# A run of up to four visits on one load of an expert's weights, in place of three

## The chip, the cores and the metric

The program runs on the 8 cores of one Trainium2 chip. Each core takes one of the 8 batch rows, holds all weights in its own inputs, and never waits for another core. The metric is the device time of the slowest core, in microseconds (us). The cores run one program, but on different tokens, so their routers make different tables and their times differ.

## What is computed

Two layers over 2048 tokens of width 1024 (and 256 context tokens, which the first layer updates and the second only reads). Layer 0 mixes by a chunked gated MLP, layer 1 by windowed attention. Each layer ends in a mixture of 16 experts, of which every token takes two:

```
s = sigmoid(h @ w_router)                       # 16 scores
best group of 4 experts, in it the two best; w = s / sum of the two
out = sum over e of gates[e] * ((silu(h @ w_gate[e]) * (h @ w_up[e])) @ w_down[e])
w_gate, w_up: 1024 x 512,  w_down: 512 x 1024, for each expert and layer
```

The mixture covers 2304 tokens in layer 0 (context and tokens) and 2048 in layer 1. The last step is a normalisation of the sum.

## The kernel before

Stages follow each other on a core: the gated MLP (`stage_stream`), the mixture of layer 0 (`stage_moe(C, 0)`), the projections, the attention, the mixture of layer 1 (`stage_moe(C, 1)`), and `stage_finish`. The change is in the two mixtures.

**Visits.** `route` (line 822 on, VectorE) counts each expert's tokens and cuts them into blocks of 128. One block of one expert is a *visit*. The visits are in the order of the experts. Layer 0 has room for 51 visits, layer 1 for 47 (`VIS`); those behind the last real one are run on expert 0, and no token reads what they give. For one visit TensorE does 8 matmuls of 512 columns for the gate, 4 transposes of the previous visit's product, 8 for up, 8 transposes of the token rows of the next visit but one, and 8 for down: `gate(v+1)`, `a_transposes(v)`, `up(v+1)`, `row_transposes(v+2)`, `down(v)`, in that order, written out by hand. ScalarE and VectorE do the silu, the product and the copies; SP stores each visit's result (`yd<-pcu_ysb`, 512 KB) from one of two buffers.

**Slots.** An expert's weights are 12288 bf16 values for each of 128 partitions (`EW`), 8192 for gate and up (`GU`), the rest for down. SBUF has `S` = 6 slots for them and one more for expert 0, which is kept loaded. Weights are loaded for *runs*: `route` cuts an expert's visits into runs of at most `RUN` (the constants of the table at column 381 are its multiples, and `r2` takes it off), and all visits of a run read the slot with the number of its first visit modulo 6. TensorE takes the slot's address from a register.

**Loads.** GpSimd issues them as indirect DMAs, two for every visit: `load(v, E.w_gu, ...)` and `load(v, E.w_down, ...)`, line 1055. The row numbers for visit v stand in `lidx`. Where v begins a run of another expert than 0 they are the expert's rows, and elsewhere they are out of bounds, and nothing is moved. In layer 0 the source is the f32 input, cast on the way; in layer 1 a bf16 copy made earlier. The same engine issues the gather of the visit's 128 token rows (`pc_ring<-h2d`, line 1074). Its order for each v is: gather for v, gate and up weights of v, down weights of v-1. These are the waits that set when they go out:

```
if v >= S:
    e.wait_ge(E.up_mm.sem, E.up_mm.at((layer, v - S + RUN - 1)))      # ahead of the gather and the gate/up load of v
if v >= RING:
    e.wait_ge(E.row_tr.sem, E.row_tr.at((layer, v - RING)))
...
if v >= S:
    e.wait_ge(E.down_mm.sem, E.down_mm.at((layer, v - S + RUN - 1, 1)))   # ahead of the down load of v
```

The slot of v was last read by the run that began at v-6, whose last visit can be v-6+RUN-1. With RUN = 3 that is v-4. The two loads and the gather share one DMA queue. TensorE waits for the landing of visit v's own gate and up load ahead of `gate(v)`, for the rows ahead of `row_transposes(v)` and for the down load ahead of `down(v)`.

Of the kernel before, what the change touches and what calls it, by code (L numbers as in the profile page):

```python
# [779 lines left out]
VIS = {0: 51, 1: 47}  # L780
S = 6
KEPT = 1
RUN = 3
RING = 4
EW = 12288
GU = 8192
# [6 lines left out]
def moe_consts():  # L793
# [9 lines left out]
    tab[:, 347:365] = np.arange(18)  # L803
    tab[:, 381:387] = RUN * np.arange(1, 7)
    tab[:, 387:397] = S * np.arange(1, 11)
# [16 lines left out]
def route(C, e, Q, layer, T, t0, gates_ready, table_mm, rank_mm, loads, tables):  # L822
# [5 lines left out]
    def step(inst, key):  # L828
        C.dve_step.up(inst, (tag, key))
        e.wait_ge(C.dve_step.sem, C.dve_step.at((tag, key)))  # L830
# [79 lines left out]
    step(e.tensor_reduce(out=run, in_=ve[:, :, 0:6], axis=AX.X, op=ALU.add), "r1")  # L910
    step(e.scalar_tensor_tensor(out=q2, in0=run, scalar=-float(RUN), in1=q2, op0=ALU.mult, op1=ALU.add), "r2")
    step(e.tensor_tensor(out=run, in0=iv, in1=q2, op=ALU.subtract), "rs")
# [78 lines left out]
def stage_moe(C, layer):  # L991
# [46 lines left out]
    with nc.Block() as block:  # L1038
# [11 lines left out]
        def _(e):  # L1050
# [3 lines left out]
            def load(v, ev, src, a, b):  # L1054
                ev[v % S].landed(e.indirect_dma_start(
                    out=slot_cols(wall, v % S)[:, a:b], out_offset=None, in_=src,
                    in_offset=bass.IndirectOffsetOnAxis(ap=Q.lidx[:, v:v + 1], axis=0),
                    bounds_check=w_rows, oob_is_err=False), (layer, v))

            def down_weights(v):  # L1060
                if v >= S:
                    e.wait_ge(E.down_mm.sem, E.down_mm.at((layer, v - S + RUN - 1, 1)))
                load(v, E.w_down, wdn, GU, EW)
# [5 lines left out]
            for v in range(nv):  # L1069
                if v >= S:  # L1070
                    e.wait_ge(E.up_mm.sem, E.up_mm.at((layer, v - S + RUN - 1)))
                if v >= RING:
# [1016 lines left out]
```

## Time and profile before

| | us |
|---|---|
| median of 3 runs | 2587.31 (2586.26 to 2593.98) |
| the profiled execution, its own time | 2587.92 |
| its span, slowest core (core 3) | 2586.3 |
| spans of the 8 cores | 2520.6 to 2586.3 |
| TensorE busy on core 3 | 1662.9 (64%) |
| mixture of layer 0, core 3 | about 776 to 1313 |
| mixture of layer 1, core 3 | about 2129 to 2465 |

The profile is of one execution. Busy times of an engine are the union of its instructions; a busy share of the DMA engines is the mean over the core's 16. Times in the trace are counted from the first instruction of the core. A line such as L1116 is a line of the kernel; all matmuls on expert weights carry L1116, the row transposes L1125, the transposes of the product L1152.

### The profile page before, as it was taken

The page shows a single profiled execution, that of the slowest core. Times are in us where ns is not written, and L with a number is a line of the kernel's source. Part 1 is how long each engine was busy: PE and PEld are TensorE (multiplying, and loading weights), DVE is VectorE, ACT ScalarE, POOL GpSimd, SP SyncE. Part 2 cuts the span into 40 slices and gives each one's busy share as a digit, 9 for nine tenths or more (in the row PEclk, how much of TensorE's full clock was granted, in tenths as well). Part 3 has the DMA queues.
Part 4 walks back from the last instruction along what each step waited for, and adds up shares of the span by engine and source line. Part 5 has one row for each costly group of instructions (what it writes and reads, how often), then busy time and mean ns, then how long its engine had stood idle before and what let it go on. Part 6 is the DMA issues. An engine that isn't in the chain of part 4 may idle for free. (4 is left out here: it accounts for less than half of the span.)

```text
span 2586.3 us, 36629 instructions; the slowest of 8 cores (2520.6 to 2586.3 us)
## 1 busy us (share of the span) xinstructions
PE 1662.9 (64%) x11104; PEld 932.3 (36%) x11104; DVE 857.5 (33%) x1534; ACT 828.6 (32%) x1357; POOL 653.9 (25%) x625
## 2 busy tenths in 40 slices
PE   2657889888717657464824565785858518887900
PEld 1424555554313323232413454343424314443500
DVE  1103434444471111111214676122313262222358
ACT  2313444443102112111214442463626302332323
POOL 2020000111004322222345542011101104443367
PEclk9877998999758888877966787686868758998955
DMA  9995665555608999999576441999992107999578
GB/s 179 161 143 118 136 134 127 127 111 114 159 21 172 189 194 198 192 187 196 135 185 222 153 141 47 181 125 136 140 135 67 61 21 249 311 304 315 149 257 303
DMA packets 117249, 420.06 MB, mean 162 GB/s; under 512 B 32080, under 2 KB 33872, under 8 KB 106192
## 3 DMA queue, kind: packets, MB, share of 16 engines
q0 software_dynamic: 72432, 266.61, 55.7%
q1 hardware_dynamic: 44640, 151.10, 16.5%
q8 instruction: 109, 1.79, 0.3%
q14 instruction: 68, 0.56, 0.1%
HBM read 782.46 MB, written 142.15 MB: 357 GB/s over the span
## 5 line engine op out<-in xcount | busy, mean ns | idle before, releaser
L1116 PE MATMUL ps<-pc_wall,pcv_hTv 128*128 x1568 | 411.9, 411 | 159.7 <-DMA pc_wall<-wgu,pc_lidx 140.4
L1116 PEld LDWEIGHTS ps<-pc_wall,pcv_hTv 128*128 128x128 bf16 x1568 | 158.8, 104 | 354.2 <-issue 231.2
L1074 POOL DMA_INDIRECT pc_ring<-h2d,pc_gid x98 | 94.4, 963 | 540.6 <-PE ps L1125 365.8
L1116 PE MATMUL ps<-pc_wall,pcv_AT 128*128 x784 | 193.5, 391 | 25.8 <-DVE pcv_AT L1231 22.1
L1832 ACT ACTIVATE pe_PT<-ps 128x512 bf16<-128x512 f32 x312 | 163.9, 601 | 125.7 <-PE ps L1726 125.2
L1192 ACT ACTIVATE pcv_hTv<-ps 128x1024 bf16<-128x1024 bf16 x98 | 100.4, 1024 | 296.7 <-PE ps L1125 292.3
L1237 DVE COPY pcu_ysb<-ps 128x512 f32<-128x512 f32 x98 | 67.8, 692 | 279.2 <-DMA yd<-pcu_ysb 146.8
L1198 ACT ACTIVATE pcv_sg<-ps 128x512 bf16<-128x512 f32 x98 | 58.5, 597 | 308.7 <-PE ps L1116 257.5
L389 POOL DMA_DIRECT2D pb_wa<-ada_w x40 | 22.4, 560 | 511.6 <-PE ps L437 348.1
L486 PE MATMUL ps<-pb_hTg,pb_win 128*128 128x256 bf16 x1152 | 136.0, 281 | 19.4 <-DMA pb_win<-a_w_in 11.6
L520 PE MATMUL ps<-pb_wout,pb_prodT 128*128 128x512 bf16 x576 | 136.7, 398 | 16.5 <-DVE pb_tmp L701 16.5
L1677 POOL TENSOR_TENSOR pe_xb<-pe_xb,pe_tmpf 128x1024 f32<-128x1024 f32 x16 | 43.0, 2685 | 397.3 <-DVE pe_tmpf L1861 397.3
L489 PE MATMUL ps<-pb_win,pb_hTg 128*128 128x512 bf16 x576 | 131.6, 390 | 12.6 <-DMA pb_win<-a_w_in 12.6
L1782 PE MATMUL ps<-pd_v,pe_PT 128*128 128x65 bf16 x1248 | 96.8, 206 | 62.6 <-DVE pe_otok L1891 60.2
L1231 DVE COPY pcv_AT<-ps 128x512 bf16<-128x512 bf16 x98 | 41.5, 423 | 269.5 <-PE ps L1152 230.8
L486 PEld LDWEIGHTS ps<-pb_hTg,pb_win 128*128 128x128 bf16 x1152 | 114.5, 101 | 39.3 <-issue 22.9
L1224 DVE TENSOR_TENSOR pcv_A<-ps,pcv_sg 128x512 bf16<-128x512 f32 x98 | 67.8, 691 | 152.2 <-PE ps L1116 106.3
L1726 PE MATMUL ps<-pd_qT,pd_kT 64*128 64x256 bf16 x624 | 93.6, 321 | 30.9 <-ACT pe_PT L1832 14.3
L1116 PEld LDWEIGHTS ps<-pc_wall,pcv_AT 128*128 128x128 bf16 x784 | 75.6, 100 | 101.1 <-issue 36.4
L1782 PEld LDWEIGHTS ps<-pd_v,pe_PT 128*128 128x128 bf16 x1248 | 76.7, 104 | 86.2 <-issue 69.4
L1211 ACT ACTIVATE pcu_ysb<-ps 128x512 f32<-128x512 f32 x98 | 58.3, 594 | 148.2 <-DMA yd<-pcu_ysb 130.6
L1531 PE MATMUL ps<-pd_hTg,pd_wq 128*128 128x256 bf16 x800 | 96.8, 277 | 0.0
(252 smaller groups left out, 2683.3 us busy)
## 6 DMA issues: line engine op xcount, KB each, us to landing
yd<-pcu_ysb SPq DMA_DIRECT2D x98, 512.0 KB
pb_wa<-ada_w POOLq DMA_DIRECT2D x40, 512.0 KB, 5.5
wgu_bf<-wgu POOLq DMA_DIRECT2D x9, 2048.0 KB, 88.5
wgu_bf<-wgu POOLq DMA_DIRECT2D x16, 768.0 KB, 9.5
xd<-pb_xr SPq DMA_DIRECT2D x18, 512.0 KB, 3.8
pd_xb<-xd SPq DMA_DIRECT2D x18, 512.0 KB
wdn_bf<-wdn POOLq DMA_DIRECT2D x9, 1024.0 KB, 100.4
pb_xin<-x SPq DMA_DIRECT2D x16, 512.0 KB, 5.0
```

What stands on the lines that cost most here:

```text
L486: m = e.matmul(out[:, q * 256:(q + 1) * 256], w_in[:, c, k, j * 128:(j + 1) * 128], hTg[:, k, :], start=(k == 0), stop=(k == 7))
L489: m = e.matmul(out[:, :], hTg[:, k, x[3] * 128:(x[3] + 1) * 128], w_in[:, c, k, :], start=(k == 0), stop=(k == 7))
L520: m = e.matmul(C.ps[6 + half][:, :], prodT[n % 2][:, j, :], w_out[:, j, half * 512:(half + 1) * 512], start=(j == 0), stop=(j == 15))
L1074: E.rows_in[v % RING].landed(e.indirect_dma_start(out=ring[:, v % RING, :], out_offset=None, in_=C.h2d, in_offset=bass.IndirectOffsetOnAxi ...
L1116: return e.add_instruction(mybir.InstMatmult(name=nc.get_next_instruction_name(), engine=mybir.EngineType.PE, ins=[rhs, e.lower_ap(lhsT, f ...
L1192: E.hT_done.up(e.activation(out=hTv[v % 2][:], in_=ps_bf16(C, 4)[:, :], func=AF.Copy), (layer, v))
L1224: E.a_done.up(e.tensor_tensor(out=A[v % 2][:], in0=C.ps[2 * (v % 2) + 1][:, :], in1=sg[v % 2][:], op=ALU.mult), (layer, v))
L1237: E.y_dve.up(e.tensor_copy(out=ysb[v % 2][:, 512:1024], in_=C.ps[7][:, :]), (layer, v))
L1531: m = e.matmul(C.ps[2 + r % 3][:, q * 256:(q + 1) * 256], wq[:, k, 2 * w[1] + q, :], h[:, k, :], start=(k == 0), stop=(k == 7))
L1726: m = e.matmul(C.ps[bank][:, col:col + 256].rearrange("p (c n) -> p c n", c=2), C.kT[p, hk, kc:kc + 128], C.qT[p, 2 * hk:2 * hk + 2, i * 1 ...
L1782: m = e.matmul(C.ps[5][:, slot * 65:(slot + 1) * 65], PT[g % 2][:, bank, col:col + 128], C.v_sb[:, vt, hk, :], start=(bi == 0), stop=(bi = ...
L1832: p_done.up(e.activation(out=PT[g % 2][:, bank, :], in_=C.ps[bank][:, :], func=AF.Exp, scale=0.125), (g, bank))
```

## The change

`RUN` becomes 4. By that `route` cuts an expert's visits into runs of at most four, so that an expert with four visits is loaded once and not twice, and one with five is loaded for four and one visit and not for three and two. The two waits above name visit v-3 and no longer v-4: all that GpSimd issues for a visit, the gather included, waits until one visit later.

```
 VIS = {0: 51, 1: 47}
 S = 6
 KEPT = 1
-RUN = 3
+RUN = 4
 RING = 4
```

## Rows read from the trace of the kernel before

**Rows 1.** Spans and mean granted clock of the cores; four of eight.
```profile
core 0: 2561.9 us, clock 0.804
core 1: 2562.3 us, clock 0.804
core 2: 2571.9 us, clock 0.799
core 3: 2586.3 us, clock 0.803
```

**Rows 2.** What TensorE waited for ahead of weight matmuls, core 3: us, times.
```profile
  DMA pc_wall<-wgu,pc_lidx: 140.4, 15
...
  DMA pc_wall<-wgu_bf,pc_lidx: 18.7, 7
```

**Rows 3.** Core 3, stretches: length, PE, PEld, DVE, ACT, POOL busy; clock, DMA share, GB/s.
```profile
812.00:816.00 4.00, 4.00 (x23) 1.96 (x22) 1.12 (x2) 1.76 (x3) 2.81 (x3) 1.00 0.75 127
816.00:1240.00 424.00, 261.25 (x1353) 123.41 (x1350) 67.81 (x113) 80.99 (x113) 110.90 (x114) 0.81 1.00 194
...
2155.00:2180.00 25.00, 25.00 (x135) 11.98 (x133) 6.66 (x12) 7.76 (x12) 8.81 (x9) 0.90 0.52 148
2180.00:2395.00 215.00, 185.93 (x1094) 93.71 (x1093) 54.29 (x91) 64.55 (x91) 88.36 (x91) 0.97 1.00 312
```

**Rows 4.** GpSimd's queue in layer 0, cores 3 and 0: packets, MB, engines' share.
```profile
q0 software_dynamic: 18768, 70.04, 78.8%
...
q0 software_dynamic: 18768, 63.75, 80.3%
```

**Rows 5.** The same queue in layer 1, cores 3 and 0.
```profile
q0 software_dynamic: 17296, 62.69, 68.3%
...
q0 software_dynamic: 17296, 59.55, 66.3%
```

**Rows 6.** Gate/up load issues, layer 0, cores 0 to 7 in order: ns, first and last start.
```profile
L1055 POOL DMA_INDIRECT pc_wall<-wgu,pc_lidx x51: 986/990/1044, 781.4 to 1251.8; - x51
...
L1055 POOL DMA_INDIRECT pc_wall<-wgu,pc_lidx x51: 986/992/1042, 781.4 to 1250.1; - x51
...
L1055 POOL DMA_INDIRECT pc_wall<-wgu,pc_lidx x51: 986/990/1042, 780.5 to 1275.3; - x51
...
L1055 POOL DMA_INDIRECT pc_wall<-wgu,pc_lidx x51: 986/990/1042, 776.9 to 1286.1; - x51
...
L1055 POOL DMA_INDIRECT pc_wall<-wgu,pc_lidx x51: 987/991/1043, 781.7 to 1270.6; - x51
...
L1055 POOL DMA_INDIRECT pc_wall<-wgu,pc_lidx x51: 986/990/1042, 786.6 to 1250.3; - x51
...
L1055 POOL DMA_INDIRECT pc_wall<-wgu,pc_lidx x51: 986/990/1042, 779.1 to 1242.5; - x51
...
L1055 POOL DMA_INDIRECT pc_wall<-wgu,pc_lidx x51: 986/990/1042, 785.2 to 1271.0; - x51
```

**Rows 7.** TensorE on core 3, layer 0, in order of time: start, us, instruction, [idle before].
```profile
915.25 1.94 PE L1116 MATMUL ps<-pc_wall,pcv_hTv 128*128 x8 [0.51 <-DMA pc_wall<-wgu,pc_lidx]
...
930.52 3.57 PE L1116 MATMUL ps<-pc_wall,pcv_hTv 128*128 x8 [9.21 <-DMA pc_wall<-wgu,pc_lidx]
...
934.31 2.16 PE L1116 MATMUL ps<-pc_wall,pcv_hTv 128*128 x8
...
943.88 1.89 PE L1116 MATMUL ps<-pc_wall,pcv_hTv 128*128 x8
```

**Rows 8.** GpSimd on core 3: issue of visit 6's gate and up load.
```profile
813.11 0.99 POOL L1055 DMA_INDIRECT pc_wall<-wgu,pc_lidx  x1 [0.27 <-issue]
```

**Rows 9.** TensorE on core 3, layer 1: gates of visits 13 and 14.
```profile
2225.18 1.89 PE L1116 MATMUL ps<-pc_wall,pcv_hTv 128*128 x8
...
2233.10 1.89 PE L1116 MATMUL ps<-pc_wall,pcv_hTv 128*128 x8 [1.90 <-DMA pc_wall<-wgu_bf,pc_lidx]
```

**Rows 10.** DMA issues of core 5, 2180 to 2340 us: count, KB, us to landing.
```profile
pc_ring<-h2d,pc_gid POOLq DMA_INDIRECT x22, 16.9
```

More of the change, by code:

```diff
@@ L782 @@
 KEPT = 1
-RUN = 3
+RUN = 4
 RING = 4
```

## The prediction

> **What bounds the kernel now.** I read the spans of the cores first. Core 3 sets the time with 2586.3 us, core 2 is 14 us behind, cores 0 and 1 are 24 us behind [rows 1], and the other four lie between 2520.6 and 2566.9. The cores never wait for one another, so the result is the slowest of eight separate sums, and a change that helps them unequally can hand the last place to another core.
>
> Then the 40 slices and the stretches of the two mixtures. In layer 0 the 16 DMA engines of core 3 are busy 1.00 of the time for 424 us on end, while the matmuls are busy 261 of these and the granted clock is 0.81 [rows 3]. The table of waits gives the other side: TensorE waits 140.4 us in 15 pieces for a gate/up load to land [rows 2]. So layer 0 is bound by the bytes that the DMA engines carry. In layer 1 they are also at 1.00 from 2180 to 2395, but TensorE is busy 186 of those 215 us at a clock of 0.97 and waits only 18.7 us for loads [rows 2, 3]: both are nearly full there.
>
> **How many loads there are.** A load is 128 rows of 12288 bf16 values, 3.146 MB; a gather is 0.262 MB and there are 51 in layer 0. Core 3's queue carried 70.04 MB, and 18 x 3.146 + 51 x 0.262 = 70.0: 18 loads. Core 0's 63.75 MB make 16 [rows 4]. In layer 1 the same sum with 47 gathers (12.3 MB) gives 16 loads on core 3 and 15 on core 0 [rows 5]. Counting the router's choices on the reference's inputs gives the same numbers, and for cores 0 to 7 in layer 0: 16, 16, 17, 18, 17, 16, 16, 17 loads before and 15 or, on core 3, 16 after; in layer 1: 15, 15, 15, 16, 15, 16, 17, 16 before and 15 everywhere after. Fifteen is one load for each expert but the kept one. Core 3 is therefore the core with the most to gain: 2 loads and 1. Its expert with five visits (22 to 26) keeps two loads; cut 4 and 1 in place of 3 and 2 it moves no fewer bytes.
>
> That it does what it says is seen in the trace too: the gate at 915.25 is that of visit 14, the fourth of its expert, which waited for a load of its own, and the next expert's gate at 930.52 waits 9.21 us for the load behind it [rows 7].
>
> **Part 1: a load less in layer 0.** What is one worth? Across the cores, from the first to the last issue, cores 0 and 1 (16 loads) take 470.4 and 468.7 us, cores 2 and 4 (17) 494.8 and 488.9, core 3 (18) 509.2 [rows 6]; of three more, which repeat it, cores 5 and 6 (16) take 463.7 and 463.4 and core 7 (17) 485.8. The means are 466.6, 489.8 and 509.2: (509.2 - 466.6) / 2 = 21.3 us a load. From below, the gates of visits 14 and 15, with one load and one visit between them, stand 15.3 us apart [rows 7]. From above, the queue's whole share, 0.788 of 524 us, over 18 loads is 22.9 us [rows 4]. I take 21.3, a mean over cores that differ in just this. Two loads: -42.6 us on core 3, one: -21.3 on cores 0 and 1.
>
> The Trainium skill (DMA: Bandwidth & Descriptors, "Anatomy of one DMA — SWDGE (gpsimd) path") puts a DMA at about 2.0 us and its bytes over 436 GB/s. By that a load of 3.146 MB is some 9.2 us, core 3's two are 18.4, and the sum below would end some 24 us higher. The trace does not agree for layer 0, where the f32 source is cast on the way: all queues together moved 194 GB/s at a DMA share of 1.00 [rows 3].
>
> **Part 2: everything is issued one visit later.** A visit takes 6.0 us when nothing is late: the gates of visits 13 and 14 are 7.9 us apart, 1.9 of it the wait [rows 9]. The waits move from v-4 to v-3. Behind the waiting instruction on GpSimd stand the gather, the gate/up load and the previous visit's down load; SP's queue has the result stores alone and is not moved past anything. As long as the DMA engines have work, later issue costs nothing, since the queue's work and not its issue sets the landing. What has to be priced is how long they run dry. The bounds are 0 and 6.0 us for each load.
>
> - Runs of two visits. The next load now waits for the up matmuls of the visit ahead of this run's first gate. It is queued before the run begins: 0.
> - Runs of three. It waits for the up matmuls of the run's own first visit, which end 6.0 us after its gate (930.52 to 934.31 + 2.16) [rows 7]. From an issue to full DMA engines is 2.9 us (813.11 to 816) [rows 3, 8] and the gather ahead of it takes 1.2, so its data flow 10 us after the gate. Until then the engines have the run's down load, a third of 21.3 or 7 us, and a visit's traffic, gather and store, 0.79 MB at 194 GB/s or 4 us. 11 covers 10: 0, or 3 if the store is not there yet.
> - Runs of four. It waits for the second visit's up matmuls. These end at 943.88 + 1.89, or 15.3 us after the first gate [rows 7], and the data flow at 19.4. The cover is 7 + 2 x 4 = 15: 4 us dry, with bounds of 0 and 6. Not all of it is lost, as a late store then runs alone: I take 3.
>
> Core 3 has three runs of four in layer 0 (-42.6 + 9), cores 0 and 1 one each (-21.3 + 3).
>
> At the start of layer 0 the first loads wait for nothing. Visit 6 begins core 3's second run; its load went out at 813.11, when the engines stood at 0.75 [rows 3, 8], and will go out up to 6.0 us later. Visit 6 itself had slack. I take 2 (0 to 6) for core 3, and 1 for cores 0 and 1, where two loads are ahead of the first that waits.
>
> **Part 3: layer 1.** A load at 312 GB/s is 3.146 / 0.312 = 10.1 us; the visible part of the one that goes on core 3 is only the 1.9 us of visit 14 [rows 3, 9]. As the engines are at 1.00 for the 160 us behind it, the price is near the upper end: -8. Against it stands the start. From 2155 to 2180 the engines are at 0.52 and then at 1.00 to the end of the loads [rows 3]: the busy stretch starts with the first loads that wait, and these go out a visit later. A stretch of fixed work that starts 6.0 us later ends up to 6.0 us later, less what TensorE's own pace hides: I take +4.5 (0 to 10, the upper end with some dry time in runs of three) on every core. So layer 1 is -3.5 on core 3 and +4.5 on cores 0 and 1, which lose no load there.
>
> The gathers have two visits, 12 us, from their release to their use, where they had three. In the middle of layer 1 one takes 16.9 us to land [rows 10], which looks as if it would now come late. But that is the queue ahead of it, and the same work is through at the same time whenever the gather was issued. Cost 0; uncovered, it is the 6.0 us at a visit that the upper ends hold.
>
> TensorE pays for its waits at the start of a run, 3.57 us for eight matmuls at 930.52 against 1.89 at 943.88 [rows 7], the lower and the higher of its clock's two levels. In layer 0 that is beside the DMA work and changes no term.
>
> **The sum.** Core 3: -42.6 + 9 + 2 - 8 + 4.5 = -35.1, span 2586.3 to 2551.2. Core 0: -21.3 + 3 + 1 + 4.5 = -12.8, 2561.9 to 2549.1; core 1 the same, 2562.3 to 2549.5. Core 2 (two loads, two runs of four in layer 0, none in layer 1) -42.6 + 6 + 1 + 4.5 = -31.1, 2571.9 to 2540.8. The slowest is core 3, or by a hair one of the first two, at 2551.2. The execution took 2587.92 with a span of 2586.3, 1.6 more, and is 0.6 above the median of the runs, 2587.31: 2551.2 + 1.6 - 0.6 = 2552. The last place is shared by three cores; core 3's three loads are worth 50.6 gross, but cores 0 and 1 cap what shows at 26.
>
> **The rivals.**
> A. The queue never runs dry. Core 3 goes to 2586.3 - 42.6 - 8 = 2535.7, cores 0 and 1 to 2541.0, so 2542. For it: the share of 1.00 now. Against it: the 0.75 and 0.52 at both starts, which exist already with the longer lead [rows 3].
> B. Runs of three run dry a little, 1 us each. On cores 0 and 1 they are most runs in both layers, 15 of them: 2549.5 + 15, so 2565. For it: 11 us of cover against 10 is thin, and 16 engines don't end together. Against it: runs of two, which follow, catch up.
> C. The lead is too short: each run of three waits, at its own first visit, for a load that went out too late. This is the slower side. One visit late is 6.0 us, and 15 such runs on core 1 make 2549.5 + 90, or 2640; the time before is passed at (2586.3 - 2549.5) / 15 = 2.5 us a run, and it is slower than can be told from it at 3.0. At 3.5 us the time is 2602. For it: layer 1, where both sides are full and the landing has no reserve. Against it: in layer 0 the cover of a run of three would have to be 7 us and not 11, the down load alone. The Trainium skill has a rule that speaks for it (DMA: Bandwidth & Descriptors, "Rules for kernel authors"): issue a DMA early and wait for it late. Whether the trace agrees is open: its rows show the queue dry at the two starts alone.
> D. The loads go but the time is hidden elsewhere, because a load is worth 15.3 and not 21.3: core 3 ends at 2551.2 + 12, so 2564.
>
> **How the numbers follow.** The forecast, 2545 to 2560, has 0.58; A 0.15; B and D together 0.19; C 0.05; anything else 0.03. The range runs from 2536 to 2572: below A's 2542 by what the mean of cores may be off, above B's 2565 by the same. What this measurement can tell from no change is 0.3% or 7.8 us, so faster means under 2579.5. The forecast, A, B and D are faster whole, 0.92; C lies half on the slower side and, with the rest, gives 0.04 the same and 0.04 slower.
>
> **What would show it.** In the changed profile: core 3's queue in layer 0 at 63.7 MB and in layer 1 at 59.5; from first to last load issue in layer 0 some 33 us less on core 3 and 18 less on core 0; no gate that waits one visit behind another; the DMA share of layer 0's long stretch at 0.97 or more (under 0.93 it is B or C); layer 1 on core 0 longer by some 4 us; spans of cores 0, 1 and 3 within 6 us of each other. It is wrong if waits for gate/up loads in layer 1 grow well past 30 us on cores 0 and 1, or if the long stretch in layer 0 shows gaps behind runs of three.

## The result, and the profile after

The change makes the kernel faster: the ratio of its time to that of the kernel before is 0.9891, with an interval of 0.9863 to 0.9919. The median of all 10 executions is 2573.13 us (2557.58 to 2626.35) against 2594.85 for the kernel before in the same series. In some executions the cores of one die ran at a lower granted clock and took longer: the two medians hold these, and every ratio and mean span in this document leaves them out. Timed again in a later series, beside the experiments, the ratio is 0.9859 (0.9829 to 0.9888). The forecast was 2552 against 2587.3, or 0.986.

The spans of the cores in the profiled execution of 2569.71 us answer to [rows 1]; these are core 0 and the two longest:

```profile
core 0: 2517.9 us, clock 0.808
...
core 3: 2568.1 us, clock 0.797
...
core 7: 2567.9 us, clock 0.801
```

Core 3 is still last, now with core 7 at its side, which the forecast did not count among the last. Core 3's span fell by 18.2 us, not by 35. The next views say that this is not for want of gain in the mixtures.

First the bytes. GpSimd's queue on core 3 in layer 0, then in layer 1 (packets, MB, share of the 16 engines), as [rows 4, 5]:

```profile
q0 software_dynamic: 18768, 63.75, 74.5%
...
q0 software_dynamic: 17296, 59.55, 65.8%
```

63.75 MB are 16 loads and 59.55 are 15: two loads and one are gone, as the router's counts said.

Then the place where they were, TensorE around visits 14 and 15 of layer 0, as [rows 7] (start, us, instruction, idle before and what ended it):

```profile
916.61 1.89 PE L1116 MATMUL ps<-pc_wall,pcv_hTv 128*128 x8
...
918.56 1.89 PE L1116 MATMUL ps<-pc_wall,pcv_hTv 128*128 x8
...
920.74 1.89 PE L1116 MATMUL ps<-pc_wall,pcv_AT 128*128 x8
927.25 3.57 PE L1116 MATMUL ps<-pc_wall,pcv_hTv 128*128 x8 [4.63 <-DMA pc_wall<-wgu,pc_lidx]
```

The gate at 916.61 is that of visit 14, and it has no wait. Visit 15, the next expert's first, still waits, 4.63 us where it was 9.21, and its gate stands 10.6 us behind that of visit 14 where it was 15.3. A reader who looks only at what TensorE waits for ahead of a gate would find no gain at all. These are its waits on core 3 for the gate/up loads of layer 0 and of layer 1, and for the token rows of both (us in total, times, longest):

```profile
PE ps L1116 <- DMA pc_wall<-wgu,pc_lidx: 141.0, 16, 15.3
PE ps L1116 <- DMA pc_wall<-wgu_bf,pc_lidx: 26.7, 11, 4.6
PE ps L1125 <- DMA pc_ring<-h2d,pc_gid: 23.9, 10, 6.8
```

The sum of waits for gate/up loads in layer 0 was 140.4 and is 141.0 us. Layer 0 is still bound by the bytes, and the bound is lower. TensorE's busy time between the first and the last weight matmul of layer 0 did not move either (344.8 and 344.2 us). What went is its other idle time in the layer: the waits for token rows fell from 25.6 to 16.3 us, and the idle time ahead of down matmuls and of the transposes of the product, which the trace puts down to VectorE, from 24.0 to 1.3 (a down matmul waits for its weights too, and a wait for both is put down to one). On core 1 the shift is plainer: ahead of its gates the waits rose from 48.5 to 117.9 us, and ahead of its down matmuls they fell from 77.1 to 1.3. So the sum of one kind of wait says nothing of the gain.

From the first gather to the last down matmul, layer 0 took 537.2 us on core 3 and takes 502.5, layer 1 took 335.8 and takes 328.0. That is 42.5 us less in the two mixtures. The same trace has the rest of the span 24 us longer: the mixture of layer 0 starts 9.9 us later, and the stages between the two mixtures take 14.8 us more. None of these stages was changed, and they move by as much without the change: over the profiled executions of all kernels here, core 3's mixture of layer 0 starts between 773.2 and 788.5 us, and the stretch between the mixtures takes 796.9 to 830.7 us.

The stretches of core 3 (length, PE, PEld, DVE, ACT and POOL busy, granted clock, DMA share, GB/s), as [rows 3]:

```profile
828.00:1200.00 372.00, 242.46 (x1252) 115.81 (x1249) 62.56 (x104) 74.01 (x105) 102.39 (x105) 0.80 0.97 195
870.00:880.00 10.00, 10.00 (x50) 4.78 (x49) 1.80 (x3) 2.33 (x4) 2.91 (x3) 0.78 0.89 116
900.00:915.00 15.00, 15.00 (x94) 7.90 (x93) 4.18 (x8) 4.82 (x7) 5.87 (x6) 0.94 0.69 165
...
2170.00:2385.00 215.00, 187.48 (x1066) 92.75 (x1065) 53.12 (x88) 63.69 (x89) 86.22 (x88) 0.94 0.93 290
```

The long stretch is at 0.97 where it was 1.00. Where the engines run dry can be read off: 900 to 915 lies in the run of four that begins with visit 11, ahead of the load for visit 15, and a share of 0.69 leaves 0.31 of 15 us, or 4.7 us, dry. In the other two runs of four the share is 0.81 from 960 to 975, 2.9 us dry, and 0.64 from 1000 to 1010, 3.6 us. 870 to 880 lies in the run of three that begins with visit 8, and 0.11 of 10 are 1.1. Over the runs at the end (1020 to 1200) the share is 1.01. Layer 1's full stretch went from 1.00 to 0.93. Whether the missing loads or the later issue make this dry time is a question for the experiments.

### The profile page after: what moved, and what is told of

It reads as the page before. It is cut to its first block and busy times, and to the rows that moved or that the text cites. A ratio compares the mean times of both kernels' runs of the same rounds, so it can differ in the third digit from the quotient of the medians.

```text
span 2568.1 us, 36629 instructions; the slowest of 8 cores (2517.9 to 2568.1 us)
## 1 busy us (share of the span) xinstructions
PE 1673.7 (65%) x11104; PEld 936.4 (36%) x11104; DVE 858.3 (33%) x1534; ACT 828.2 (32%) x1357; POOL 652.4 (25%) x625
## 5 line engine op out<-in xcount | busy, mean ns | idle before, releaser
L1116 PE MATMUL ps<-pc_wall,pcv_hTv 128*128 x1568 | 421.2, 418 | 167.8 <-DMA pc_wall<-wgu,pc_lidx 141.0
L1116 PE MATMUL ps<-pc_wall,pcv_AT 128*128 x784 | 186.9, 382 | 2.6 <-DVE pcv_AT L1231 2.6
L520 PE MATMUL ps<-pb_wout,pb_prodT 128*128 128x512 bf16 x576 | 140.8, 407 | 13.8 <-DVE pb_tmp L701 13.8
L489 PE MATMUL ps<-pb_win,pb_hTg 128*128 128x512 bf16 x576 | 134.3, 395 | 12.5 <-DMA pb_win<-a_w_in 12.5
L1231 DVE COPY pcv_AT<-ps 128x512 bf16<-128x512 bf16 x98 | 41.6, 424 | 282.4 <-PE ps L1152 282.4
L1726 PE MATMUL ps<-pd_qT,pd_kT 64*128 64x256 bf16 x624 | 93.8, 321 | 29.3 <-ACT pe_PT L1832 14.1
L1782 PEld LDWEIGHTS ps<-pd_v,pe_PT 128*128 128x128 bf16 x1248 | 77.1, 104 | 89.1 <-issue 72.0
L520 PEld LDWEIGHTS ps<-pb_wout,pb_prodT 128*128 128x128 bf16 x576 | 59.1, 104 | 89.3 <-issue 33.1
```

Source lines behind the costliest of these rows:

```text
L489: m = e.matmul(out[:, :], hTg[:, k, x[3] * 128:(x[3] + 1) * 128], w_in[:, c, k, :], start=(k == 0), stop=(k == 7))
L520: m = e.matmul(C.ps[6 + half][:, :], prodT[n % 2][:, j, :], w_out[:, j, half * 512:(half + 1) * 512], start=(j == 0), stop=(j == 15))
L1116: return e.add_instruction(mybir.InstMatmult(name=nc.get_next_instruction_name(), engine=mybir.EngineType.PE, ins=[rhs, e.lower_ap(lhsT, f ...
L1726: m = e.matmul(C.ps[bank][:, col:col + 256].rearrange("p (c n) -> p c n", c=2), C.kT[p, hk, kc:kc + 128], C.qT[p, 2 * hk:2 * hk + 2, i * 1 ...
L1782: m = e.matmul(C.ps[5][:, slot * 65:(slot + 1) * 65], PT[g % 2][:, bank, col:col + 128], C.v_sb[:, vt, hk, :], start=(bi == 0), stop=(bi = ...
```

## The experiments

All spans below are means over the executions of a kernel, core by core; those of the kernel before are from the same series. There are three series, each on a chip of its own: 12 executions of the kernel before stand beside the change once more, the delay alone, the loads alone and the gather with runs of four; 8 beside the two visits of delay, the two kernels with runs of five and the one without loads; 10 beside the two with the change in layer 0 alone. Durations of a mixture are from the first gather to the last down matmul in the one profiled execution of each kernel, as a mean over the cores named. The kernel before was profiled once, outside these series, so such a duration carries the scatter of single executions: the layer 0 of the change took 502.5, 505.9 and 519.8 us on core 3 in three of them, while its mean over the eight cores was 486.3, 484.8 and 487.5.

### The change once more

> The change itself once more, for the spans of all eight cores over several executions. Theory 1 (the forecast's steps are right and its error is that it took the spans of one execution of before as fixed): ratio 0.985 to 0.992, layer 0 of core 3 some 35 us shorter, and the last core is core 3 or core 7 depending on the execution. Theory 2 (the later issue costs far more than the 6 us a core that the forecast gave it): the same ratio, but the cores that lose one load only (0, 1, 5, 6) gain under 10 us on the mean.

The ratio is 0.9859 (0.9829 to 0.9888). The cores' mean spans in six executions against twelve of the kernel before, cores 0 to 7:

```
before  2560.7 2565.9 2567.1 2607.8 2573.8 2524.1 2550.8 2577.8   last: core 3, 12 times of 12
after   2545.0 2562.4 2518.8 2567.4 2533.0 2530.2 2537.0 2540.1   last: core 0 once, 1 twice, 2 once, 3 twice
```

Core 3 gains 40.4 us. The slowest core of an execution is on the mean 2607.8 before and 2569.6 after, 38.2 less. Cores 2, 3, 4 and 7, which lose two loads in layer 0, gain 41.8 on the mean, cores 0, 1, 5 and 6, which lose one, 6.7. That is what theory 2 said of these four. It does not speak for theory 2: with the loads gone and nothing issued later (below) the same four gain 5.9. With the same layer 0 they gained 20.9 in the last series, so a good part is scatter. Theory 1 has the ratio right and the names wrong: core 7 was last in none of these executions. Layer 0 of core 3 is 31.3 us shorter. A single core's span varies from execution to execution with a standard deviation of 5 to 16 us before and up to 28 after. So one execution's order of the cores says little, the profiled one's too, except for a core that is last by more than that. Core 7, last or close to it in the first series (mean 2563.2 in six executions), is at 2540.1 here.

In this series core 3 of the kernel before takes 2607.8 us as a mean, where the one profiled execution of the kernel before had 2586.3; spans are compared within a series, and across series only the ratio.

### The delay alone

```
-  e.wait_ge(E.up_mm.sem, E.up_mm.at((layer, v - S + RUN - 1)))         # RUN = 3: v - 4
+  e.wait_ge(E.up_mm.sem, E.up_mm.at((layer, v - 3)))
-  e.wait_ge(E.down_mm.sem, E.down_mm.at((layer, v - S + RUN - 1, 1)))
+  e.wait_ge(E.down_mm.sem, E.down_mm.at((layer, v - 3, 1)))
```

> The delay alone: runs of up to three as before, so as many loads as before, but each slot's next load, its gather and its down load wait for visit v-3 in place of v-4. Theory 1: up to 2 us in layer 0 and 4.5 us in layer 1, so the slowest core 2 to 9 us longer, ratio 1.001 to 1.0035. Theory 2: 15 to 30 us longer, ratio 1.006 to 1.012.

The ratio is 1.0028 (1.0000 to 1.0056), and the slowest core is 7.5 us longer. Layer 0 takes 511.0 us as a mean over the cores against 508.5, layer 1 333.5 against 328.9. These +2.5 and +4.6 lie half a microsecond or less from theory 1's terms of 2 and 4.5. The mean span of all cores is 2.8 us longer. Theory 2, that the later issue is dear, began at 1.006 and is just out at one visit. Core 3's stretches show the little there is, a DMA share of 0.98 in layer 0 and of 0.91 in layer 1 (2180 to 2395) for 1.00 in both:

```profile
828.00:1240.00 412.00, 244.74 (x1277) 116.77 (x1274) 64.67 (x107) 76.51 (x107) 105.87 (x108) 0.80 0.98 191
```

This kernel has no runs of four, so it prices the later issue for runs of two and three alone.

### The loads alone

The runs stay at three and the waits at v-4. The table of loads marks offset 0 and offset 4 from an expert's first visit, and visits from the fourth on take the kept slot (in short form; `base` is the expert's first visit):

```
+  q2 = iv - base;  w2 = (q2 == 4)
   q2 = (q2 < 0.5)
+  q2 = q2 + w2                       # begins a load
+  slot = slot + (S - slot) * (iv - base >= 2.5)
```

> The loads alone: the waits stay at visit v-4, and no expert's fourth visit has a load of its own; a fifth has one. The fourth and later visits compute with the weights of expert 0 in place of their own, so those tokens' results are not the reference's. The loads are as many as in the change (16 and 15 on core 3). Theory 1 and theory 2 both: 21 us less for each load gone in layer 0 and 8 in layer 1, so core 3 some 50 us shorter, cores 0 and 1 some 21, the slowest core 40 to 45 us less, ratio 0.982 to 0.985. If a load is worth 15 us only (rival D), 30 us less, ratio 0.988 to 0.990, and then the delay costs nothing.

The ratio is 0.9843 (0.9813 to 0.9874), the slowest core 36.0 us less, and core 3's queue carries the same 63.75 MB as with the change. Layer 0 is shorter by 16.0 us on the cores that lose one load there (494.4 to 478.4) and by 34.5 on those that lose two (522.6 to 488.1). A load is worth 16 to 17.3 us, between rival D's 15.3 and the forecast's 21.3. Core 3 alone gives less, 25.9 us for its two. The ratio is as expected, by spans that were not: core 3 gains 41.6 us for 50, cores 0 and 1 gain 2.6 and 1.3 for 21, though their layer 0 is 16.6 and 13.4 us shorter in the profiled execution. The standard deviation of these two cores' spans is 14 and 20 us here; whether anything else takes the rest of their gain is open.

Layer 1 shows no gain as a mean over all cores (328.9 to 328.7), but that mean mixes two kinds. The four cores that lose a load there (3, 5, 6, 7) are 5.4 to 12.5 us shorter, 9.6 on the mean; the four that lose none lie between 10.8 shorter and 26.3 longer.

In layer 0 delay and loads add up, as far as single executions can show it: -16.0 + 2.2 = -13.8 for one load, and the change's layer 0 measured -14.1, -14.4 and -14.6 in three profiles; -34.5 + 2.7 = -31.8 for two, against -30.3, -32.9 and -27.4.

This kernel also parts the dry time from the delay. On core 3 its long stretch is at 0.98, with the waits where they were, and one moment stands out, in the run of four that begins with visit 11, ahead of the load for visit 15, which is issued at 914.1:

```profile
828.00:1200.00 372.00, 233.89 (x1246) 112.18 (x1243) 61.78 (x104) 74.09 (x104) 101.57 (x104) 0.81 0.98 188
900.00:920.00 20.00, 13.94 (x73) 6.91 (x74) 3.62 (x6) 4.79 (x7) 3.93 (x5) 0.74 0.68 155
```

A share of 0.68 over 20 us is 6.4 us of dry time in a run of four, without the later issue. As means over the eight cores the same stretch is at 1.01 before, 1.00 with the loads alone and 0.97 with the change. Of 372 us that makes about 10 us more dry time by the later issue, while layer 0 of the change is only 3 us longer than with the loads alone (486.3, 484.8 and 487.5 for 483.3, means of all cores). Why the dry time costs less than its own length is open.

### Two visits of delay

```
-  ... v - S + RUN - 1 ...     # RUN = 4: v - 3
+  ... v - 2 ...
```

> The change with one more visit of delay: runs of up to four and the same loads, but gather, gate/up load and down load of a visit wait for visit v-2. Theory 1 (later issue costs only the time in which the DMA engines run dry, and the cover of a run of two or three is used up by now): the first visit of delay cost 3 us on the mean of the cores, this one costs much more, since in a run of two the next load goes out only after the run's first visit and in one of three after its second: some 4 us for each run, 30 to 60 us in all on every core, ratio to before 0.998 to 1.010. Theory 2 (a visit of delay has a fixed price, about the 0.3% measured for the first): 7 us more than the change, ratio 0.988 to 0.990.

The ratio is 1.0316 (1.0280 to 1.0352): 3.2% slower than before and some 4.6% slower than the change. The first visit of delay cost 0.3%, by its interval at most 0.6%; the second cost eight times that upper bound. So a visit of delay has no fixed price, and theory 2 falls; theory 1 has the kind right and the size too low (it gave at most 1.010). Layer 0 takes 524.4 us for 486, layer 1 402.4 for 331. Core 3 shows the dry engines in both:

```profile
828.00:1240.00 412.00, 245.08 (x1268) 116.60 (x1266) 64.39 (x107) 75.62 (x107) 105.86 (x108) 0.78 0.86 178
2180.00:2480.00 300.00, 230.79 (x1220) 110.40 (x1219) 61.37 (x102) 71.40 (x102) 99.69 (x102) 0.88 0.68 227
```

And its timeline in layer 1 shows the chain for one expert's first visit:

```profile
2300.72 1.89 PE L1116 MATMUL ps<-pc_wall,pcv_hTv 128*128 x8
...
2303.43 0.96 POOL L1074 DMA_INDIRECT pc_ring<-h2d,pc_gid  x1 [2.37 <-PE ps L1125]
...
2304.66 0.99 POOL L1055 DMA_INDIRECT pc_wall<-wgu_bf,pc_lidx  x1 [0.27 <-issue]
...
2315.91 3.20 PE L1116 MATMUL ps<-pc_wall,pcv_hTv 128*128 x8 [5.28 <-DMA pc_wall<-wgu_bf,pc_lidx]
```

The up matmuls of visit v-2 start at 2300.72 and end 1.89 later; the gather goes out at 2303.43, the load at 2304.66, and the gate that needs it starts at 2315.91, 11.3 us after the issue. Without its wait the gate would have started 5.28 us earlier, one visit, 6.0 us, behind the issue of its load. The wait is the difference. On core 3 such waits come 13 times in layer 1, for 15 loads, and make 66.2 us; with the change they were 11 and 26.7 us.

### Runs of five, with the gather behind the wait and ahead of it

```
-RUN = 4
+RUN = 5                              # waits at v - 2; one load more gone, on core 3 alone
```

> Runs of up to five, with waits for visit v-2 as that needs: core 3 loses its last second load of an expert (15 in layer 0), the other cores none. Both theories: the kernel with the waits alone at v-2, less 20 us on core 3 only. So by theory 1 slower than the change on every core but perhaps core 3, ratio to before 0.995 to 1.008; by theory 2 0.985 to 0.989, with cores 0 and 1 last.

1.0342 (1.0304 to 1.0380), like the delay alone. The last second load of core 3 is gone: its layer 0 takes 513.3 us where the same delay with runs of four had 528.4. That does not reach the result, since every other core pays for the delay. Theory 1 (at most 1.008) again has the sign and not the size.

> Runs of up to five with the gather of the token rows ahead of the wait for the slot. The gathers then never wait for visit v-2. Theory 1: 0 to 15 us less than with the gather behind the wait, as rows asked for one visit ahead of their use are late by themselves; still no better than the change. Theory 2: as runs of five without it, within 3 us.

For this one the wait for the up matmuls stands behind the gather, ahead of the gate/up load. The ratio is 1.0148 (1.0124 to 1.0173), 1.9% better than with the gather behind the wait. That is 48 us, three times the upper end of what theory 1 gave, and it is still slower than the change. Layer 0 takes 503.8 us for 520.1, layer 1 376.7 for 401.7. But this edit moves two things. The rows are asked for earlier, and the gate/up load no longer has the gather's issue between its release and its own, 1.2 us in the timeline above (2303.43 to 2304.66). TensorE's waits in the traces tell them apart. As means over the cores, between the first and the last weight matmul of each layer, the two mixtures together are 41.3 us shorter. The waits for rows fell by 17.5 us (11.1 to 0.9 and 8.3 to 1.0), and the waits for gate/up loads by 18.2 (158.5 to 154.3 and 70.2 to 56.2); TensorE's busy time is 8.2 us less. Core 3's waits for layer 1's loads, first with the gather behind the wait and then ahead of it:

```profile
PE ps L1116 <- DMA pc_wall<-wgu_bf,pc_lidx: 69.6, 13, 6.7
...
PE ps L1116 <- DMA pc_wall<-wgu_bf,pc_lidx: 53.6, 13, 5.7
```

13 waits are 16.0 us shorter, 1.2 each, as much as the load goes out earlier. So with one visit between release and use the late rows are worth some 17 us of this gain of 41 and the earlier loads as much.

### The gather ahead of the wait, with runs of four

```
-                if v >= S:
-                    e.wait_ge(E.up_mm.sem, E.up_mm.at((layer, v - S + RUN - 1)))
                 if v >= RING:
                     e.wait_ge(E.row_tr.sem, E.row_tr.at((layer, v - RING)))
                 (gather of v)
+                if v >= S:
+                    e.wait_ge(E.up_mm.sem, E.up_mm.at((layer, v - S + RUN - 1)))
                 load(v, E.w_gu, wgu, 0, GU)
```

> The change, with the gather of visit v's token rows ahead of the wait for the slot: it waits for the row transposes of visit v-4 alone, and the gate/up load alone waits for visit v-3. Theory 1 (a gather's landing is set by the work ahead of it in the queue): no different from the change within 3 us. Theory 2 (part of what the delay costs is rows that come late, above all in layer 1): 5 to 12 us less than the change, ratio 0.984 to 0.987, with the waits for the row gathers gone from TensorE in layer 1.

0.9860 (0.9831 to 0.9889), the same as the change beside it (0.9859). The slowest core is 2569.9 for 2569.6. The mean over all cores is 6.0 us less (2535.7 for 2541.7), in four and six executions whose single spans vary by 10 us and more, so it may be nothing. In layer 1, where theory 2 looked for the gain, TensorE's waits for rows were 1.1 us a core with the change and are 1.5 here: there was nothing to win. The step "gathers: cost 0" holds where the queue is kept fed.

### The change in layer 0 alone

Runs of four with v-3 in layer 0, runs of three with v-4 in layer 1, and the same with the gather ahead of the wait.

> The change in layer 0 alone: runs of up to four with waits for visit v-3 in layer 0, runs of up to three with waits for visit v-4 in layer 1. Theory 1 with the forecast's terms: layer 1 goes back by 3.5 us on core 3 and gains 4.5 us on cores 0 and 1, which lose no load there; as all three share the last place, the slowest core is within 4 us of the change, ratio 0.984 to 0.989. If most of what the delay costs falls in layer 1, cores 0, 1, 2 and 4 are 8 us or more faster than with the change.

> The same, with the gather of the token rows ahead of the wait for the slot in both layers. Theory 1: within 3 us of the one without on the slowest core. Rival (late rows cost something on every core): 5 us or more less on the mean of all cores, as the gather ahead of the wait gave with runs of four in both layers, and then the fastest kernel of the study, ratio 0.980 to 0.985.

0.9873 (0.9834 to 0.9911) and 0.9870 (0.9822 to 0.9919). Neither is told apart from the change, and neither is faster. Against the kernel before of the same series, core 3 gains 31.4 us with layer 0 alone and 40.4 with both layers. Cores 0, 1, 2 and 4, which lose no load in layer 1, gain 31.9 as a mean with layer 0 alone and 27.1 with both. Those are the two halves of the forecast for layer 1, -3.5 and +4.5, as -9 and +5, each with an uncertainty of about its own size. The 8 us or more that would have put most of the delay's cost in layer 1 did not come. The rival of the last expectation, a gain of 5 us on the mean of the cores, did not come (2543.0 for 2540.0).

### No loads at all

The slot is the kept expert's for every visit, and no load is marked; every visit computes with expert 0's weights.

> The change without any load of weights in the mixtures but the kept one: every visit computes with the weights of expert 0, so the result is not the reference's. It shows what is left of the two mixtures when the DMA engines have only gathers and result stores: by TensorE's pace of 6 us a visit 51 visits make some 305 us in layer 0 in place of 480 to 510, and 47 make 282 in layer 1 in place of 300 to 310. All theories agree on layer 0; in layer 1 it bounds what any order of the loads can still gain there, 20 to 30 us.

On core 3 layer 0 takes 286.9 us from the first to the last load issue, where it takes 480.5 with the change and took 509.2 before [rows 6], and in the middle of it TensorE is busy without a gap:

```profile
880.00:980.00 100.00, 100.00 (x616) 51.48 (x615) 30.76 (x51) 36.68 (x52) 50.40 (x52) 1.00 0.41 135
```

So some 190 us of layer 0 are still the loads', far more than the change took. In layer 1 the same measure is 263 for 306 on core 3. From the first gather to the last down matmul cores 0 to 3 are 22 to 43 us shorter there than with the change, 33 on the mean, where 20 to 30 were expected.

## Why the prediction came out as it did

- **What bounds it, and how many loads go.** Both held: 63.75 and 59.55 MB on core 3, and layer 0's gain goes with the number of loads that a core loses.
- **Part 1, what a load is worth in layer 0.** Mis-sized: 21.3 us a load in the forecast, 16 to 17.3 measured with the loads alone. The step that failed is the slope over cores that differ in their loads. They differ in other things too: with the loads alone seven cores have 15 loads and take 446 to 455 us from first to last issue, and core 3, with one more, takes 483.5. The value was also taken from the side of the range nearer to the whole share of the queue. Two loads came to -34.5 on the mean and to -25.9 on core 3, not to -42.6. The Trainium skill's figure (DMA: Bandwidth & Descriptors, "Anatomy of one DMA — SWDGE (gpsimd) path", about 2.0 us and the bytes over 436 GB/s) would make an estimate of 9.2 us for such a load taken as one DMA; for the cast loads of layer 0 the measurement is nearly double and decides.
- **Part 2, the price of the delay in layer 0.** Mis-sized the other way: 11 us on core 3 and 4 on cores 0 and 1. What measures it is the change against the loads alone, as both have the same loads: 1.4 to 1.9 us in three profiles on the one-load cores, 1.6 to 7.1 on the two-load cores, 4.3 on the mean. The delay alone, 2.2 and 2.7, has only the terms for runs of three and for the start in it, and there the forecast of 1 to 2 was near. The dry moments are where the forecast put them: 4.7, 2.9 and 3.6 us in the runs of four (forecast 4), 1.1 in a run of three (0 to 3), none seen over the runs at the end. That dry time is lost time was not shown: a like moment of 6.4 us stands in the trace with the loads alone, and the change pays less than its dry time. The two errors, a load priced too high and the delay too high, nearly cancel: -31.6 was forecast for core 3's layer 0, -34.7, -31.3 and -17.4 were measured in three executions, and on the mean of the two-load cores -30.3, -32.9 and -27.4. A right sum is here no proof of its terms; that it came so near is in part luck.
- **Part 3, layer 1.** -3.5 on core 3 and +4.5 on cores without a load to lose: -7.8 and -5.3 in core 3's two traces, and +4.6 as the mean of all cores with the delay alone. For the load's own price, -8 in the forecast, the loads alone gave 5.4 to 12.5 us on the cores that lose one or two, beside a scatter of the others that is larger: near, and not settled.
- **The gathers.** Cost 0 held with runs of four and not as a rule: with the queue dry and one visit less of lead, TensorE waited 19 us a core for rows, and 2 when they were asked for ahead of the wait.
- **The sum over the cores.** Ratio 0.986 forecast, 0.9891 and 0.9859 measured. What the forecast did not have is that the other stages of a core move by 10 us and more between executions. It took the spans of one execution as each core's own and named cores 0 and 1 as those that cap the gain; in the first series core 7 was last three times of six and cores 3, 4 and 5 once each, in the second it was cores 0 to 3 in turn. With several cores within the scatter, the slowest of them is later than any one's mean. The two intervals overlap; why the first series shows some 8 us less gain than the second stays open. In the kernel before, core 3 stands out by 14 us in the first profile and by 30 in the mean of the second series, which may be part of it.
- **The rivals.** A, never dry, is out (0.97, 0.93), and its 2542 us would be a ratio of 0.9825, below both intervals. B needed 1 us for each run of three on cores 0 and 1, 15 in all: the delay alone moved their spans by +1.4 and -7.4 us. D was close on the price of a load. Its 2564 us, a ratio of 0.9910, lies in the first interval as the forecast's does and outside the second; the loads alone (0.9843) and the small price of the delay speak against it. C, the slower side, did not come at one visit of delay. At two it did: layer 0 and layer 1 together are some 110 us longer than with the change, 3.7 us for each of 30 loads. The Trainium skill's rule beside it (DMA: Bandwidth & Descriptors, "Rules for kernel authors", issue a DMA early and wait for it late) agrees with 1.0028 at the first visit of delay and 1.0316 at the second: what lateness costs has a knee here, and the change stopped ahead of it.
- **What would show it.** As said came the megabytes, the DMA share of 0.97, and from first to last load issue in layer 0 28.7 us less on core 3 (33 forecast) and 17.4 less on core 0 (18). Four signs did not hold. A gate that waits one visit behind another is there: on core 3 visit 26, the fifth of its expert, starts at 1022.10 after 7.51 us of wait, and visit 27 at 1040.17 after 9.19. Layer 1 on core 0 is shorter in this trace and not 4 us longer (302.6 to 298.1 from first to last load issue), and 317.6 in the other, so that this sign is within the scatter. The spans of cores 0, 1 and 3, which should have been within 6 us of each other, are 50 us apart. And a gap behind a run of three, which the forecast named as a sign against itself, shows, if only of 1.1 us. The other sign against it did not come: the waits for gate/up loads in layer 1 on cores 0 and 1 went from 8.1 and 11.1 us to 27.0 and 24.9, under the 30 it named.

## What to carry to other kernels

When a stage is bound by the bytes its DMA engines carry, price an edit by the bytes it removes, and price a later issue by the time in which the engines run dry, as an upper bound: here the price was less than that. It was next to nothing while a part of the last transfer was still queued at the new issue time, and it jumped when the lead no longer covered one transfer: compare lead and landing time for the shortest run, not the mean one. Where the metric is the slowest of several cores, look at every core's span over several executions before naming the one that the gain must reach. And where an edit moves an instruction past a wait, ask what else now goes out earlier.

## What the runs showed that was not expected

The steepness is the first: with the same loads, waits at v-4, v-3 and v-2 go from 1 to 1.0028 (runs of three) and from 0.9859 to 1.0316 (runs of four).

The second is open. With no loads in the mixtures, in the one execution that was profiled, cores 4 and 5 took 387.2 and 389.3 us in layer 0 from first to last load issue and the other six 286 to 304. The granted clock of core 5 in the middle of it is 0.97, where core 3 had 1.00:

```profile
880.00:980.00 100.00, 82.90 (x462) 39.95 (x460) 22.93 (x39) 28.27 (x39) 37.60 (x39) 0.97 0.30 102
```

Its DMA share is 0.30. Neither number accounts for a stretch that is a third longer. VectorE waits 145.7 us in 34 pieces and ScalarE 145.3 in 28 for something that the trace does not show ("remote"):

```profile
DVE pcv_AT L1232 <- remote: 145.7, 34, 6.7
```

A wait of that kind, 13.3 us on ScalarE, also stood near the start of core 3's layer 0 in the trace of the kernel before. No run here was made to find its cause.
